# Twenty-eight more products of a constant table in the delta rule, three attentions, a norm and a choice of tokens

## The edit

The helper's counts are raised in four functions, and one call is added. In `attention`, two products stand ahead of the first scores, and four in place of three behind the scores of pairs 0 and 1. In `delta_tiles`, seven stand in place of three. In `norm_tiles`, eight in place of four, in the two last turns alone. In `route`, 36 in place of 32, in layer 1 alone. These are 12 + 4 + 8 + 4 = 28 products, 283 in place of 255. No other instruction, wait or transfer is changed.

```diff
@@ attention
+                keep_busy(k, pe, 7, 2)
                 score(0)
-                keep_busy(k, pe, 7, 3)
+                keep_busy(k, pe, 7, 4)
                 score(1)
-                keep_busy(k, pe, 7, 3)
+                keep_busy(k, pe, 7, 4)
                 for i in range(N):
                     if i + 2 < N:
                         score(i + 2)
@@ delta_tiles
             def stage(t, s):
                 if t == 0 and s == 1:
-                    keep_busy(k, pe, CHAIN, 3)
+                    keep_busy(k, pe, CHAIN, 7)
                 if s >= 1:
                     pe.wait_ge(moved.sem, moved.of(at(t, s - 1)))
                     pe.wait_ge(lifted.sem, lifted.of(at_act(t, s - 1)))
@@ norm_tiles
                             elif placed and t >= 3:
                                 if s >= 2:
                                     pe.wait_ge(moved.sem, moved.of(s - 1))
-                                keep_busy(k, pe, 4 + 2 * (s % 2), 4)
+                                keep_busy(k, pe, 4 + 2 * (s % 2), 4 if t < nt else 8)
                             pe.wait_ge(normed.sem, normed.of(s + 1))
                             if s >= 2:
                                 pe.wait_ge(moved.sem, moved.of(s - 1))
@@ route
             for i in range(2, len(row_jobs)):
                 gate_row(i)
-            keep_busy(k, pe, 2, 32)
+            keep_busy(k, pe, 2, 32 if ntq > NTL else 36)
             pe.wait_ge(moved.sem, moved.of(2))
```

## What the kernel has to compute

```python
# first block: three mixers side by side, then a feed-forward
def step(S, inp):                                   # the delta rule, token by token
    r_t, w_t, k_t, v_t, kk_t, a_t = inp
    s_kk = einsum('bhij,bhj->bhi', S, kk_t)
    S = S * w_t[:, :, None, :] - s_kk[..., None] * (kk_t * a_t)[:, :, None, :] + v_t[..., None] * k_t[:, :, None, :]
    return S, einsum('bhij,bhj->bhi', S, r_t)
ob = forgetting_attention_group(q, k, v, f_logit, f_bias)      # softmax attention with a decay

# second block, layer l of 2
o_a, o_b = window_gqa_latent(...), neighbourhood_latent(...)   # softmax attentions
x = layer_norm(ALPHA * x + g1 * o)
h2 = modulate(x, sh2, sc2)
aff = softmax(h2 @ w_router); g, idx = top_k(aff.T, 2 * n_tok // 16)   # each of 16 experts chooses its tokens
x = layer_norm(ALPHA * x + g2 * ec_moe(h2, ...))
```

## The kernel as it stood

| | us |
|---|---|
| median of three timed runs | 2797.27 |
| lowest and highest of them | 2796.23, 2799.51 |
| the profiled execution, by the same clock | 2799.38 |
| its span, first to last instruction | 2797.6 |
| TensorE busy in it | 2711.5 (97%) |
| VectorE busy | 1151.7 (41%) |
| ScalarE busy | 605.4 (22%) |
| mean granted clock of TensorE | 0.991 |

### Its profile

How to read it: one execution, slowest core, us unless ns; L and a number is a source line. 1 busy time by engine, 2 the same in 40 slices (tenths; PEclk the granted TensorE clock), 3 DMA queues, 4 the chain that set the end, 5 groups by cost and what they waited for, 6 DMA issues and landing times. The chain is left out here.

```text
span 2797.6 us, 36776 instructions
## 1 busy us (share of the span) xinstructions
PE 2711.5 (97%) x15502; PEld 1575.6 (56%) x15502; DVE 1151.7 (41%) x2420; ACT 605.4 (22%) x1277; POOL 80.0 (3%) x73
## 2 busy tenths in 40 slices
PE   8998989999999999999999999999999999999998
PEld 7786755688864556764633333333777564444442
DVE  3623444477740368676610001113776660111112
ACT  4212225210110211561400000001315331001002
POOL 0000000000000010000001111100100000000000
PEclk9999999999999999999999999999999999999999
DMA  4227781122221110300589999996202049999995
GB/s 154 74 94 290 279 333 39 76 91 91 88 97 59 42 62 16 121 17 23 200 337 395 403 403 398 397 393 256 74 16 121 16 159 367 422 422 422 422 422 233
DMA packets 87480, 582.05 MB, mean 208 GB/s; under 512 B 10186, under 2 KB 11754, under 8 KB 21780
## 3 DMA queue, kind: packets, MB, share of 16 engines
q1 hardware_dynamic: 78244, 554.66, 49.9%
q0 software_dynamic: 6544, 21.24, 2.5%
q10 hardware_dynamic: 2528, 3.80, 0.4%
HBM read 561.96 MB, written 17.70 MB: 207 GB/s over the span
## 5 line engine op out<-in xcount | busy, mean ns | idle before, releaser
L3231 PE MATMUL ps<-ring,xsL 128*64 128x512 f32 x1320 | 292.6, 594 | 0.9 <-ACTq L218 0.9
L3492 DVE TENSOR_TENSOR hidL<-hidL,ps 128x1024 f32<-128x1024 f32 x16 | 19.5, 1221 | 469.3 <-PE ps L3231 469.3
L3231 PEld LDWEIGHTS ps<-ring,xsL 128*64 128x64 f32 x1320 | 95.1, 137 | 192.3 <-issue 191.0
L1846 PE MATMUL ps<-ring,actT 128*128 128x512 f32 x352 | 151.6, 592 | 1.1 <-PEq L2040 1.1
L3231 PE MATMUL ps<-ring,htL 128*64 128x512 f32 x640 | 143.9, 600 | 3.4 <-ACTq L218 3.2
L866 PE MATMUL ps<-both,ring 128*128 128x264 f32 x640 | 143.8, 386 | 1.3 <-PEq L643 1.3
L866 PEld LDWEIGHTS ps<-both,ring 128*128 128x128 f32 x640 | 121.4, 190 | 22.9 <-issue 2.3
L3522 ACT ACTIVATE hidL<-ps 128x1024 f32<-128x1024 f32 x16 | 16.4, 1023 | 537.9 <-PE ps L3239 302.5
L291 PE MATMUL ps<-const 128*128 128x256 f32 x510 | 123.5, 396 | 2.4 <-ACTq L218 1.7
L2045 PE MATMUL ps<-tsum,wsum 128*128 128x257 f32 x528 | 122.2, 380 | 0.1
L1846 PEld LDWEIGHTS ps<-ring,actT 128*128 128x128 f32 x352 | 66.6, 190 | 84.2 <-issue 84.2
(11 more groups left out here) (591 smaller groups left out, 4185.2 us busy)
## 6 DMA issues: line engine op xcount, KB each, us to landing
ring<-in_w_exp SPq DMA_DIRECT2D x245, 1024.0 KB, 13.6
ring<-in_w SPq DMA_DIRECT2D x73, 1024.0 KB, 5.0
tokens_b<-in_w_exp SPq DMA_DIRECT2D x63, 1024.0 KB, 12.5
ring<-in_w_mod SPq DMA_DIRECT2D x48, 1024.0 KB, 5.5
h<-in_w_exp SPq DMA_DIRECT2D x37, 1024.0 KB, 18.5
lent<-in_w_exp SPq DMA_DIRECT2D x26, 1024.0 KB, 16.7
both<-in_w_exp SPq DMA_DIRECT2D x13, 1024.0 KB, 19.7
gb<-in_rows SPq DMA_DIRECT2D x8, 512.0 KB
```

What stands on the lines that cost most here:

```text
L1846: mm = pe.matmul(ps[:, 2 * j + half, :], actT[:, f, P * j:P * j + P], s[:, kk, half * BANK:(half + 1) * BANK], start=f == 0, stop=f == FT ...
L3231: mm = pe.matmul(ps[HD * par:HD * par + HD, bank + half, :], lhsL(kk, par), weights(kk)[:, half, par, :], start=kk == 0, stop=kk == KD - 1 ...
L3492: dve.tensor_tensor(h[:, :], h[:, :], src, ALU.mult).then_inc(hid.sem, 1)
```

## Forecast, written ahead of the run

TensorE was taken to set the pace nearly everywhere, so products not covered by a wait are paid for: 1.71 + 3.28 + 0.05 - 1.1 = +3.9 us on 2797.27 gives 2801.2 us, range 2795.5 to 2806.0.

## Measured

About level: a run takes 0.14% more time than it did.

The changed kernel took 2802.51 us in the median of 16 runs (2797.38 to 2809.15), the kernel before 2797.18 us beside it (2792.48 to 2800.60). The ratio, with its 95% interval, is 1.0014 [1.0008, 1.0021]: +3.9 us, between 2.2 and 5.9, so a little slower, clear of 0; the 3.9 itself is less than the 0.2% (5.6 us) that the forecast took as what can be told. The two medians lie 5.3 us apart. The forecast was 2801.2 us, +3.9: the ratio meets it, the medians lie 1.4 us above it. How far its terms came too, the stages tell.

What follows compares the result with a forecast made beforehand.

Steps and rivals of the forecast that it cites:

- The price of a product: At all edited places: one added product takes 0.43 us at 2.4 GHz, and 0.85 us at 1.2 GHz.
- The delta rule: Four more products ahead of the next step, covered by nothing, delay the whole chain by 1.71 us.
- The attentions: Four more products in each of three attentions cost 3.28 us together; bounds 2.6 and 5.1.
- of 0.43 us 0.31 is covered: Second attention, fourth product behind first scores: waiting for VectorE's minimum hides 0.31 us, so 0.12 is paid.
- The pair: Two products ahead of each attention's first scores, with nothing beside them: 0.86 us paid in full.
- The choice: Second choice of tokens: four more products, covered by VectorE's search, cost 0.05 us; bounds 0 and 0.4.
- The norm: Between the expert layers: eight products fill idle time, the clock stays at 2.4 GHz, -1.1 us.
- The fall that the forecast derived from it: Norm: the clock falls between the two rows of eight as before, making the sum take +3.4 us, not -1.1.
- The sum: Whole kernel: 1.71 + 3.28 + 0.05 - 1.1 = +3.9 us, 2801.2 us, +0.14%.
- The last eight at 1.2 GHz: Rival at the norm's last tile: eight products run at the lower clock, total 2805.7 us, slower; chance 0.20.
- Absorbed: Rival: delays vanish in the chain's tail and later attention waits, leaving the norm's -1.1, 2796.2 us; chance 0.17.
- The clock saved in other executions: Rival: products prevent clock falls at the delta rule and three attentions, 10 us, giving 2791 us; chance 0.08.

Runs made afterwards that it cites:

- c1: Kernel before with 44 products in place of 32 in the second choice of tokens; one execution, choice stage 27.83 us against 24.34.
- a2: Kernel before with only the delta rule's products raised, seven in place of three; ratio 1.0005 [0.9996, 1.0015].
- b4: Kernel before with eight products in place of four at the norm's last tile but one alone; ratio 0.9996 [0.9988, 1.0005], norm 48.25 us.
- b3: Kernel before with four products in place of three behind the attentions' first and second scores; one execution, layer 0 109.03 us, layer 1 87.30.
- c2: Kernel before with eight products in place of four at the norm's last tile alone; one execution, norm 51.66 us against 49.75.
- a1: Kernel before with only the attentions' twelve products added (2, 4 and 4 in place of 0, 3 and 3); ratio 1.0020 [1.0010, 1.0029].

## Review

### Why the prediction was right, and where it was not

**The price of a product** held: 0.43 us in the delta rule, the choice (c1) and the attentions.

**The delta rule**, +1.71 foreseen: +1.72 at the step, and 148.15 - 146.42 = 1.73 still there at the last tile, 140 us later. Nothing took it back; the tail behind it didn't either (a2 beside b4).

**The attentions** are the term that was mis-sized: 3.28 us foreseen, 1.73 + 1.69 + 1.68 = 5.1 measured, the forecast's upper bound for it. (The 1.73 of the first attention is read at its turned probabilities, at clock 1.00; with the end at the lower clock the whole stage is 52.64 and 54.14 us.) The step that failed is "of 0.43 us 0.31 is covered": the end of the third product was put at 1142.49 and the scores at 1142.80. But the scores didn't start when the last product's slot ended; b3 shows that the row holds them 0.21 us longer. Of the cover of 0.31 us this leaves 0.10, and 0.43 - 0.10 = 0.33 is paid, as measured (1.92 - 1.59). The pair was mis-sized in the same way, by 0.17. The number stood in the rows: three products in the delta rule were 1.28 us and their step came 1.50 behind their start.

**The choice**, +0.05: +0.04.

**The norm**, -1.1: -1.08 (49.75 to 48.67), by the way that was foreseen. The Trainium skill (TensorE: Matmul & The Clock Gate, "Part 4: PE-mode transpose") says that transposes don't count as busy for the clock gate as other products do. The fall that the forecast derived from it, at +3.4 us, did not come in any of the four executions that could show it. That doesn't settle whether transposes count: where the clock fell TensorE had waited at least 1.6 us on both sides of them, where it held only behind them. Nor is the gain there in every execution: in c1, where the clock fell later and was back ahead of the last transposes, the norm as it was took 48.63 us.

**The sum** by the stages is 1.73 + 5.1 + 0.04 - 1.08 = +5.8 us, 1.9 over the forecast and all of it from the attentions. The ratio says +3.9, between 2.2 and 5.9, so it holds both; the medians, 5.3 us apart, lie nearer to the 5.8. That the 3.9 of the ratio agrees with the forecast is luck: three terms came as foreseen, the fourth was 1.8 us too small. With 5.8 the change would stand on the bound between no change and slower, which the forecast gave 0.05 for this very cause, too little.

**The rivals.** *The last eight at 1.2 GHz* needs the idle time ahead of the first transposes; c2 put it back and got it. *Absorbed* falls by a1 and a2: the attentions are longer by what the scores are late, and neither the stage behind them nor the delta rule's tail is shorter for it. *The clock saved in other executions*: all three attentions' places are at 1.00 in both kernels; in the delta rule, starred in the table, a fall came in six of nine executions with three products, in one of two with seven, in one of three with none. Seven don't prevent it.

**What one pair of profiles would have told**: +0.9 us. Stages that no edit touches differ between the two executions by as much as the change: the group norm 15.70 and 14.26, the projections behind layer 1's attentions 73.20 and 71.51, layer 1's experts 470.96 and 469.26, all for the changed kernel by chance, and the mixers' inputs 198.75 and 200.24 against it. The prediction named this as what could hide its 4 us.

### What to carry to other kernels

Products that only keep TensorE busy paid where they filled idle time just ahead of a stretch in which the clock was seen to fall; at the other places each cost what no wait covered, up to its full length, and where the clock was at full speed already more of them gained nothing. Before adding to such a row, read what the instruction behind it waits for, and count what the row takes beyond its products' slots (some 0.2 us here): the cover ends when the next instruction could start, not when the last product's slot ends. Where executions differ by more than the edit, compare the lengths of stages at the same clock, and leave the total to many runs.

### What the runs showed of the hardware

What a row takes beyond its slots: from the start of a row of such products to the instruction behind it, where that doesn't wait for another engine, it is 0.14 to 0.22 us more than 0.214 a record, while the profile counts TensorE as busy. At the scores and the delta rule's step (0.17 to 0.22) part of it lies at the first record, part behind the last. At the norm's last transposes in the kernel after it is 0.14 (3.56 - 16 x 0.214), nearly all of it at the first record. What decides whether there is a part behind the last was not tried.

The lower clock comes in pieces that cost much the same. In the delta rule, with three products, the column reads 146.42 where the clock stood at 1.00, 147.96 and 147.97 with one such piece, 149.66 and 149.67 with two: 1.5 to 1.6 us a piece, at one of several places, from the same instructions. The 16 runs of the changed kernel show the same from outside: 2797.4 and 2797.8 us at a mean clock of 0.995, 2800.1 to 2806.2 at 0.992, 2809.2 at 0.989. That is a spread of 12 us, three times the change. What decides in which execution a piece comes was not tried.
